# Whole value tiles split in one operation on ScalarE and one on VectorE, semaphores in place of drains, and a reordered tail

**Profiler page.** One profiled execution on the slowest core, in us unless ns is written; L12 is line 12 of the kernel. 1 busy time (PEld: TensorE's weight loads), 2 busy tenths in 40 slices (PEclk: granted clock), 3 DMA queues, 4 the chain that ended last, 5 costly groups with the idle time before them and its releaser, 6 DMA issues.

```text
span 1935.7 us, 34544 instructions
## 1 busy us (share of the span) xinstructions
PE 1906.1 (98%) x10830; PEld 1666.6 (86%) x10830; DVE 1347.6 (70%) x2305; ACT 987.4 (51%) x1518; POOL 1397.5 (72%) x962
## 2 busy tenths in 40 slices
PE   9999999999999999999999999999999999999996
PEld 8999888888998888888888888888788888888885
DVE  1754012214688877765899989997788888888887
ACT  4544434435445556567455554545555555554553
POOL 6887878887878899988788777775456556566631
PEclk9999999999999999999999999999999999999998
DMA  9555657577869878677977777777799999999983
GB/s 298 170 157 158 204 152 227 175 231 182 210 150 203 190 187 191 169 184 190 248 167 181 167 177 168 176 167 230 267 328 333 340 329 343 358 351 356 357 316 116
DMA packets 197498, 440.60 MB, mean 228 GB/s; under 512 B 29409, under 2 KB 40545, under 8 KB 196273
## 3 DMA queue, kind: packets, MB, share of 16 engines
q1 hardware_dynamic: 182000, 384.53, 69.2%
q0 software_dynamic: 14416, 50.61, 7.6%
q10 hardware_dynamic: 1008, 4.52, 0.7%
HBM read 426.79 MB, written 12.78 MB: 227 GB/s over the span
## 4 chain that ended last, share of the span: by engine, by line
PE 77%; POOL 9%; issue 6%; DMA 4%; DVE 2%; ACT 1%; DVEq 0%; SPq 0%; POOLq 0%; ACTq 0%
PE ps L1807 26%; PE ps L1762 17%; PE ps L1763 9%; PE ps L1502 7%; PE ps L1504 7%; PE ps L1503 7%; POOL u_lo L1426 5%; POOL w_lo L1388 4%; PE ps L1744 3%; DMA v_raw<-in_peer_v 1%; DMA u_raw<-in_peer_u 1%; DMA act_dram<-far_act 1%; PE ps L1618 1%; DVE u_t L1054 0%; DMA raw<-in_w_in 0%
## 5 line engine op out<-in xcount | busy, mean ns | idle before, releaser
L1426 POOL TENSOR_TENSOR u_lo<-u_t,u_hi 128x512 fp32r<-128x512 f32 x512 | 653.0, 1299 | 128.7 <-ACT u_hi L639 126.1
L1762 PE MATMUL ps<-xT,u_hi 128*128 128x512 f32 x2048 | 724.2, 398 | 0.5 <-POOL u_lo L1426 0.4
L1763 PE MATMUL ps<-xT,u_lo 128*128 128x256 f32 x2048 | 571.3, 279 | 0.0
L1388 POOL TENSOR_TENSOR w_lo<-raw,w_hi 128x1024 fp32r<-128x1024 f32 x174 | 431.0, 2491 | 101.3 <-ACT w_hi L508 94.8
L639 ACT ACTIVATE u_hi<-u_t 128x512 fp32r<-128x512 f32 x512 | 320.8, 632 | 350.9 <-DVE u_t L1054 350.1
L1762 PEld LDWEIGHTS ps<-xT,u_hi 128*128 128x128 f32 x2048 | 384.5, 188 | 89.5 <-issue 0.9
L1054 DVE STREAM_TRANSPOSE u_t<-u_raw 128x512 f32<-128x512 f32 x512 | 355.0, 701 | 98.2 <-PE ps L1763 58.1
L1763 PEld LDWEIGHTS ps<-xT,u_lo 128*128 128x128 f32 x2048 | 386.0, 188 | 0.0
L508 ACT ACTIVATE w_hi<-raw 128x1024 fp32r<-128x1024 f32 x175 | 184.8, 1059 | 272.5 <-PE ps L1504 265.0
L1451 POOL DMA_INDIRECT sp_rows<-in_peer_v,sp_at x128 | 156.6, 1224 | 191.8 <-DVE far_sum L1265 166.6
L1807 PE MATMUL ps<-v_hi,m_hi 128*128 128x512 f32 x868 | 267.1, 378 | 6.4 <-DVE m_lo L1277 6.1
(11 more groups left out here) (233 smaller groups left out, 2692.4 us busy)
## 6 DMA issues: line engine op xcount, KB each, us to landing
u_raw<-in_peer_u SPq DMA_DIRECT2D x512, 256.0 KB, 4.8
v_raw<-in_peer_v SPq DMA_DIRECT2D x252, 512.0 KB
raw<-in_w_in SPq DMA_DIRECT2D x111, 512.0 KB, 3.8
raw<-in_w_out SPq DMA_DIRECT2D x32, 512.0 KB, 3.8
raw<-in_w_peer_q SPq DMA_DIRECT2D x128, 128.0 KB, 4.6
act_dram<-act_w ACTq DMA_DIRECT2D x4, 1024.0 KB, 6.8
act_dram<-far_act SPq DMA_DIRECT2D x64, 64.0 KB, 5.1
x_again<-in_x SPq DMA_DIRECT2D x1, 2048.0 KB, 8.0
```

The source lines that it names most:

```text
L1388: pool.tensor_tensor(w_lo[:, k, :], raw[:, k, :], w_hi[:, k % HI_RING, :].bitcast(F32), ALU.subtract).then_inc(lo_done, 1)
L1426: pool.tensor_tensor(u_lo[:, r, :], u_t[:, r, :], u_hi[:, r, :].bitcast(F32), ALU.subtract).then_inc(ulo_done, 1)
L1762: pe.matmul(acc, u_hi[:, r, c], xT[:, :, kt, :], start=kt == 0, stop=False)
L1763: ins = pe.matmul(acc[:, 0:T], u_lo[:, r, c], xT_hi[:, kt, :], start=False, stop=kt == KT - 1)
```

**Starting point.**

| | before |
|---|---|
| time, median of 2 runs | 1936.63 us |
| the profiled execution's own time | 1937.46 us |
| its span in the profile | 1935.7 us |
| TensorE busy | 98% (1906.1 us) |
| VectorE busy | 70% |
| ScalarE busy | 51% |
| GpSimd busy | 72% |
| value stage, `v_products` (L1807), first to last matmul | about 1339 to 1921 us |
| in 1371.7 to 1870 us: TensorE, VectorE, ScalarE busy | 496.2, 427.2, 268.3 of 498.3 us |
| the same stretch: granted TensorE clock, share of the DMA engines | 1.00, 0.91 to 0.97 |
| waits of L1807 for VectorE, from 1330 us to the end | 6.1 us in 4 waits on `m_lo`, 0.2 us in one on `act_w` |

**Reference program.**

```python
def block(args):
    xb, eb, gb = args
    act = jax.nn.gelu(jnp.einsum('tkd,td->tk', u_tab[eb], xb).astype(jnp.float32), approximate=False)
    return jnp.einsum('tk,tkd->td', (gb * act).astype(xb.dtype), v_tab[eb])
...
h = _layer_norm(DEEPNORM_ALPHA * h + ffn, ln2_g[l], ln2_b[l])
```

**Modification.** In all but the first two tiles ScalarE writes the high part of a whole tile, 2048 columns, in one operation, which waits until TensorE is done with both halves of the tile two before it; VectorE subtracts the whole tile in one operation, then makes `m_lo`, and gives both counts of `v_lo_done` there, while the gathered rows of a tile are added ahead of its subtraction. Ahead of each `row_add`, a wait for the semaphore of the one before replaces the drain, which stays only at the first of each group. The last two stores of `far_act` go from SyncE's queue to ScalarE's, VectorE waits for `gate_in` four tiles later, and in the tail some applies, gains, adds and stores change places.

```diff
--- before.py
+++ after.py
@@ -437,9 +437,6 @@
             sp.wait_ge(uparts_free, UR + 4 * P)
             for s in range(2, 4):
                 load_v(s, s)
-            for s in range(2):
-                far_store(P // 2 - 2 + s, s)
-
             with sp.Fori(1, P // 8 + 1) as ii:
                 for s in range(4):
                     load_v(ii * 4 + s, s, ii * 8)
@@ -476,10 +473,11 @@
 
             for b in range(2):
                 store(0, b, y_done, b + 1)
+            store(0, 2, y_pool, 1)
             for b in range(2):
-                store(0, 2 + b, y_pool, b + 1)
-            for b in range(3):
                 store(1, b, y_done, 3 + b)
+            store(0, 3, y_pool, 2)
+            store(1, 2, y_done, 5)
             store(1, 3, y_pool, 3)
             sp.wait_ge(out_done, 16 * TT * 4)
 
@@ -728,11 +726,9 @@
 
             def v_high(ii, s, half):
                 act.wait_ge(v_in[s], ii * 32 + 32)
-                act.wait_ge(v_free, ii * 8 + 2 * s + 5)
-                act.activation(v_hi[:, 2 * (s % 2), :], v_raw[:, 2 * s, :], ACT.Copy).then_inc(v_hi_done, 1)
                 act.wait_ge(v_free, ii * 8 + 2 * s + 6)
+                act.activation(v_hi[:, 2 * (s % 2):2 * (s % 2) + 2, :], v_raw[:, 2 * s:2 * s + 2, :], ACT.Copy).then_inc(v_hi_done, 2)
                 m_high(m_hi[:, s % 2, :], ii * 4 + s, half, m_hi_done)
-                act.activation(v_hi[:, 2 * (s % 2) + 1, :], v_raw[:, 2 * s + 1, :], ACT.Copy).then_inc(v_hi_done, 1)
 
             def v_high_late(t):
 
@@ -743,6 +739,9 @@
 
             for s in range(2):
                 v_first(s)
+            for s in range(2):
+                act.wait_ge(far_done, P // 2 - 1 + s)
+                act.dma_start(act_far[P // 2 - 2 + s:P // 2 - 1 + s].rearrange("i j t -> (i j) t"), far_act[:, s, :]).then_inc(far_out[s], 16)
             for s in range(2, 4):
                 v_high(0, s, 0)
             with act.Fori(1, P // 8) as ii:
@@ -1260,7 +1259,9 @@
             def row_add(n, j):
 
                 c, k = j % S_SLOTS, n * S_PAIR + j
-                dve.drain()
+                if j in (0, S_CHUNK[0]):
+                    dve.drain()
+                dve.wait_ge(row_added, k + 1)
                 dve.wait_ge(row_in[c], (n * 2 + j // S_SLOTS) * 16 + 16 if c < S_CHUNK[1] else n * 16 + 16)
                 dve.scalar_tensor_tensor(far_sum[:], sp_rows[:, c, :], sp_w[:, slice(k, k + 1) if isinstance(n, int) else bass.ds(k, 1)], far_sum[:],
                                          ALU.mult, ALU.add).then_inc(row_added, 1)
@@ -1276,11 +1277,19 @@
 
                 dve.tensor_tensor(by_four(ml), tile_w(half, i - P // 2 * half), by_four(mh.bitcast(F32)), ALU.subtract).then_inc(done, 1)
 
-            def v_low(ii, s, half, added=()):
+            def v_low_both(ii, s, half, added=()):
+
+                for n, j in added:
+                    row_add(n, j)
+                dve.wait_ge(v_hi_done, ii * 8 + 2 * s + 2)
+                dve.tensor_tensor(v_lo[:, 2 * s:2 * s + 2, :], v_raw[:, 2 * s:2 * s + 2, :], v_hi[:, 2 * (s % 2):2 * (s % 2) + 2, :].bitcast(F32), ALU.subtract)
+                dve.wait_ge(m_hi_done, ii * 4 + s + 1)
+                dve.tensor_tensor(by_four(m_lo[:, s % 2, :]), tile_w(half, ii * 4 + s - P // 2 * half), by_four(m_hi[:, s % 2, :].bitcast(F32)),
+                                  ALU.subtract).then_inc(v_lo_done, 2)
+
+            def v_low(ii, s, half):
                 dve.wait_ge(v_hi_done, ii * 8 + 2 * s + 1)
                 dve.tensor_tensor(v_lo[:, 2 * s, :], v_raw[:, 2 * s, :], v_hi[:, 2 * (s % 2), :].bitcast(F32), ALU.subtract)
-                for n, j in added:
-                    row_add(n, j)
                 dve.wait_ge(m_hi_done, ii * 4 + s + 1)
                 m_low(m_lo[:, s % 2, :], m_hi[:, s % 2, :], ii * 4 + s, half, v_lo_done)
                 dve.wait_ge(v_hi_done, ii * 8 + 2 * s + 2)
@@ -1295,18 +1304,19 @@
             v_low(0, 0, 0)
             u_add(P // 6, 1, 1)
             weigh(P // 6, 1)
-            for s in range(1, 4):
-                v_low(0, s, 0)
-            dve.memset(far_sum[:], 0.0)
+            v_low(0, 1, 0)
+            for s in (2, 3):
+                v_low_both(0, s, 0)
+            dve.memset(far_sum[:], 0.0).then_inc(row_added, 1)
+            for s in range(4):
+                v_low_both(1, s, 0)
             dve.wait_ge(gate_in, 16)
-            for s in range(4):
-                v_low(1, s, 0)
 
             def v_low_added(n, h, half):
 
                 weights(n, h, S_CHUNK[h])
                 for s in range(4):
-                    v_low(S_FIRST + n * 2 + h, s, half, added=[(n, h * S_CHUNK[0] + c) for c in range(S_CHUNK[h]) if c * 4 // S_CHUNK[h] == s])
+                    v_low_both(S_FIRST + n * 2 + h, s, half, added=[(n, h * S_CHUNK[0] + c) for c in range(S_CHUNK[h]) if c * 4 // S_CHUNK[h] == s])
 
             for half in range(2):
                 with dve.Fori(half * (S_PAIRS // 2), (half + 1) * (S_PAIRS // 2)) as n:
@@ -1314,7 +1324,7 @@
                         v_low_added(n, h, half)
             weights(S_PAIRS, 0, P - S_PAIRS * S_PAIR)
             for s in range(4):
-                v_low(P // 4 - 2, s, 1, added=[(S_PAIRS, s)] if s < P - S_PAIRS * S_PAIR else ())
+                v_low_both(P // 4 - 2, s, 1, added=[(S_PAIRS, s)] if s < P - S_PAIRS * S_PAIR else ())
                 if s == 1:
                     dve.wait_ge(h1_in, 64)
                     dve.drain()
@@ -1372,9 +1382,9 @@
             last_shift(0)
             last_apply(0, 0)
             last_bank(1, 1)
-            last_apply(0, 1)
             last_bank(1, 2)
             last_moments(1)
+            last_apply(0, 1)
             last_shift(1)
             for b in range(3):
                 last_apply(1, b)
@@ -1444,9 +1454,9 @@
 
                 n, j = divmod(k, S_PAIR)
                 if j >= S_SLOTS:
-                    pool.wait_ge(row_added, k - S_SLOTS + 1)
+                    pool.wait_ge(row_added, k - S_SLOTS + 2)
                 elif n:
-                    pool.wait_ge(row_added, k - S_CHUNK[1] + 1)
+                    pool.wait_ge(row_added, k - S_CHUNK[1] + 2)
                 c = j % S_SLOTS
                 pool.indirect_dma_start(sp_rows[:, c, :], None, peer_v[0], bass.IndirectOffsetOnAxis(ap=sp_at[:, 1, k:k + 1], axis=0), element_offset=D - FAR).then_inc(row_in[c], 16)
 
@@ -1468,19 +1478,26 @@
                 if k - S_SLOTS + S_PAIR < P:
                     act_gather(k - S_SLOTS + S_PAIR)
 
-            def last_rest(a, b, n):
+            def last_gain(a, b, n):
 
                 o, c = h1_again[:, a, b * COL:(b + 1) * COL], slice(b * COL, (b + 1) * COL)
                 pool.wait_ge(n_done, n)
                 pool.tensor_tensor(o, o, ln2g_sb[:, c], ALU.mult)
+
+            def last_add(a, b):
+
+                o, c = h1_again[:, a, b * COL:(b + 1) * COL], slice(b * COL, (b + 1) * COL)
                 pool.drain()
                 pool.tensor_tensor(o, o, ln2b_sb[:, c], ALU.add).then_inc(y_pool, 1)
 
             ln_power(3, slice(0, 1))
-            last_rest(0, 2, 1)
+            last_gain(0, 2, 1)
             ln_power(4, slice(1, 2))
-            last_rest(0, 3, 2)
-            last_rest(1, 3, 3)
+            last_add(0, 2)
+            last_gain(0, 3, 2)
+            last_add(0, 3)
+            last_gain(1, 3, 3)
+            last_add(1, 3)
 
         @block.tensor
         def _(pe):
```

**Forecast.** TensorE was taken to bound the value stage at 4.46 us a tile. Series +35 us, gathered rows +3, late loads +1, start about -1, tail -2 to -3: about +35, so 1971 us, between 1960 and 1979.

**Effect.** The kernel now needs 1.6% more time.

The changed kernel takes 1966.62 us (median of two runs, 1964.67 and 1968.58 us) against 1936.63 us: 1.0158 times as long, 95% interval 1.0138 to 1.0177. Its profiled execution took 1964.67 us, with a span of 1962.9 us against 1935.7 us.

A forecast was written before the change was run, and what follows sets the result against it.

The forecast's parts named there:

- The series: Value stage, release to hand-over: 1.92 + 2.28 + 0.42 us, about 4.65 with hand-overs; 4.755 us a tile, +35 us over 120 tiles.
- Two gathered rows ahead of one subtraction: VectorE, once in eight tiles: the two adds do not quite fit into its gap and add some 3 us.
- Late loads: Value stage: loads that come late add 1 us.
- The start of the stage: Start of value stage: ScalarE's own store and later gate wait give back about 1 us; the fifth tile's load sets that stretch.
- The tail: After the value stage: the changed order of the tail's work gives back 2 to 3 us.

**Why the prediction was right.**

The forecast was 1971 us within 1960 to 1979, slower by less than 2%; measured were 1966.6 us, 1.6% slower. The main cause of the outcome is the one it named: since the change, the rounding of a whole tile on ScalarE, its subtraction on VectorE and `m_lo` run in series between TensorE's release of a `v_hi` place and the hand-over of the next tile in that place, 4.64 us. There are two places, and two tiles of matmuls take 2 x 4.46 = 8.92 us; a tile holds its place for 4.76 us from its first matmul, so only about 4.16 us of series can be hidden. Two tiles take 9.47 us in place of 8.92.

- The series. The forecast worked out 1.92, 2.28 and 0.42 us from the durations at 256 and 1024 columns; measured were 1.92, 2.29 and 0.42. It made 9.51 us of a pair of tiles; measured were 9.47, on average too. Over 60 pairs 0.55 us are 33 us, the forecast's term was 35; against the kernel that keeps the rest of the change but splits in halves, the value stage is 31.2 us longer (610.0 against 578.8). That it is the series and not the size of either operation was shown from three sides: VectorE alone in halves brought the time back to 1934.6 us with ScalarE's whole-tile operation still in place, making `m_hi` ahead of `v_hi`, which puts 0.32 us more into the series, cost 20 us more (1986.7 us), and with the whole-tile split taken out, the rest of the change kept, the kernel took 1933.0 us.
- Two gathered rows ahead of one subtraction, +3 us: mis-sized, hardly there. In the changed kernel's timeline the two adds run from 1600.95 to 1603.13, and the subtraction starts at 1603.04, 0.04 us after `v_hi` ends at 1603.00, against 0.03 us where one row is added. At the other places with two rows it starts at most 0.10 us after `v_hi`. They just fit.
- Late loads, +1 us: not seen as a loss. From 1330 to 1900 us ScalarE waited for `v_raw` 3 times in the changed kernel, 10.7 us in all and none of it after 1362 us, against 21 times and 46.5 us before. That the slower stage leaves the loads more time fits this, but was not tested.
- The start of the stage, -1 us: mis-sized, about -3. The forecast held that the fifth tile's load sets that stretch in any case. That load is late, but in the kernel before the wait for the gate ended 2.1 us after the tile's first half was rounded (1359.99 against 1357.89 us). With the gate wait four tiles later and both engines in halves TensorE's longest wait there fell from 4.08 to 1.39 us, and the granted clock stayed at 1.00; behind the 4.08 us it had been 0.50 (1.2 GHz), where 4 us hold 10 matmuls in place of 21. The price of the slow clock was missing in the sum. That kernel took 1933.0 us, about 3 less than the kernel before.
- The tail, -2 to -3 us: wrong. From the start of the last matmul to the end the changed kernel takes 16.0 us, the kernel before 15.2. VectorE's last apply does end earlier, 8.3 us after that start and not 12.0. But GpSimd, which computes three of the eight blocks, now ends 13.6 us after it and not 11.6. Its first add comes after a gap of 4.19 us in which it waits for nothing that the profile shows. The gap was there before too, but ahead of the second `rstd` (the factor that the norm of the second 128 tokens multiplies by), where most of it ran while the statistics for it were still being made; now it comes behind that `rstd`, and three adds and two gains queue behind it. The first and the last add of GpSimd, before and after:

```profile
1925.04 1.26 POOL L1477 TENSOR_TENSOR h_again<-h_again,ln2b_sb 128x512 f32<-128x512 f32 x1 [4.18 <-issue]
1930.81 1.26 POOL L1477 TENSOR_TENSOR h_again<-h_again,ln2b_sb 128x512 f32<-128x512 f32 x1
```

```profile
1953.93 1.26 POOL L1491 TENSOR_TENSOR h_again<-h_again,ln2b_sb 128x512 f32<-128x512 f32 x1 [4.19 <-issue]
1959.17 1.26 POOL L1491 TENSOR_TENSOR h_again<-h_again,ln2b_sb 128x512 f32<-128x512 f32 x1
```

The forecast moved VectorE's work earlier and did not follow GpSimd's chain to its end. In all seven traces with the changed tail it takes 16.0 to 16.1 us; no run has the old tail with the rest of the change.

The number came as close as it did because errors cancel in part. The series (about 2 us), the gathered rows (3), the loads (1) and the start (2) made the forecast too high; the tail, 3 to 4 us, made it too low.

What the forecast did not see at all is a second limit next to the first. With ScalarE alone in halves, where the series is short enough, the kernel took 1949.8 us and not 1936. The reason is on GpSimd: beside the whole-tile subtraction its indirect issues take 1.6 to 1.8 us each and not 1.1 to 1.2, and nine pairs in eight tiles then fill 4.5 us a tile, just above the 4.46 us that TensorE takes for one. With seven in nine weight gathers left out that kernel took 1938.3 us, while the changed kernel with the same cut stayed at 1966.1 us. So late gathers beside the whole subtraction have a price of their own, about 10 us. The changed kernel does not pay it on top: the nine pairs of issues take 4.66 us a tile by their means there (1.81 + 1.74 and twice 0.30 us), and its pace is 4.74 us a tile.

**What to carry to other kernels.**

Merging two operations saves their fixed cost (here 0.19 us on ScalarE and 0.17 on VectorE a tile) and lengthens the way from release to hand-over by what used to overlap. Before merging, add up that way, add the time from a tile's first use to its release, and compare with the number of places times the pace of the engine that bounds the stage; the busy time of the two merged engines fell here while the kernel became slower. If only one of two engines in a series can be merged within that bound, merge the first one and hand over the second's work in parts: that took 1934.6 us here. It was no gain over both in halves, 1933.0 us, as TensorE bounds the stage either way. And when an experiment gives back half of what it should, look for the next limit before doubting the first.

**What the runs showed of the hardware that was not expected.**

GpSimd's indirect DMA issues wait for VectorE's subtractions. The changed kernel's timeline of both engines (GpSimd's rows first):

```profile
1603.09 3.06 POOL L1461 DMA_INDIRECT sp_rows<-in_peer_v,sp_at  x1 [0.30 <-issue]
1606.45 0.96 POOL L1451 DMA_INDIRECT sp_w<-act_dram,sp_at  x1 [0.30 <-issue]
1607.71 2.89 POOL L1461 DMA_INDIRECT sp_rows<-in_peer_v,sp_at  x1 [0.30 <-issue]
...
1607.49 2.29 DVE L1285 TENSOR_TENSOR v_lo<-v_raw,v_hi 128x2048 fp32r<-128x2048 f32 x1 [0.90 <-ACT v_hi L730]
1609.70 0.42 DVE L1287 TENSOR_TENSOR m_lo<-act_w,m_hi 128x256 fp32r<-128x256 f32 x1
```

An issue alone takes 0.95 us. The one that starts at 1607.71, inside the subtraction, ends at 1610.60, 0.48 us after `m_lo` has ended at 1610.12; the one at 1603.09 ends at 1606.15, 0.49 us after the `m_lo` of 1605.25 to 1605.66. Of 235 issues that start between 1380 and 1880 us, 105 start while a subtraction `v_lo` runs. They take 2.67 us on average; 80 of them end 0.4 to 0.5 us after the `m_lo` behind it, and the other 25 as long after the short product `sp_w` behind that `m_lo`. The other 130 issues take 0.96 us in the median. With subtractions of half a tile, in the kernel before, 173 of 241 issues start inside one and take 1.22 us on average. Why they get through there sooner was not isolated. The Trainium skill, "SBUF — State Buffer", section "Who interferes with whom", says: "A DVE instruction with two SBUF inputs contends with a GpSimd instruction that reads SBUF". By that rule the trace agrees, as the subtraction reads two tiles in SBUF and the issue its list of rows there; that it is the reading of the list that waits was not tested. The same section tells of a probe in which `tensor_tensor` did not hold up a DMA issued by GpSimd; here it does, and the measurement decides.

The fixed cost of an operation: 1220 and 2292 ns at 1024 and 2048 columns on VectorE leave 148 ns beside 1.047 ns a column, and 1062 and 1918 ns on ScalarE leave 206 ns beside 0.836 ns. The Trainium skill, "VectorE: DVE Perf Modes", section "The TRN2 errata — SBUF-src ops pay a fixed extra latency per instruction", gives (N + 151) / 0.96 ns for a `tensor_tensor` addition in fp32, 2291 ns at 2048; for the subtraction here the trace agrees, with 2292 ns.

GpSimd's gap of 4.18 or 4.19 us ahead of its first add in the tail stands in the traces of the kernel before and of the changed kernel, though the add comes at another place in its order of work. What it waits for is not in the trace, and no run here isolates it.
